# The group weights of dilated attention: in columns instead of rows, and spread by a float32r product

**Profile.** One profiled execution on the slowest core, in us unless ns is written; L12 is line 12 of the kernel. 1 busy time (PEld: TensorE's weight loads), 2 busy tenths in 40 slices (PEclk: granted clock), 3 DMA queues, 4 the chain that ended last, 5 costly groups with the idle time before them and its releaser, 6 DMA issues.

```text
span 3762.3 us, 37110 instructions
## 1 busy us (share of the span) xinstructions
PE 3440.9 (91%) x15602; PEld 2736.4 (73%) x15602; DVE 1340.2 (36%) x2144; ACT 1133.7 (30%) x1553; POOL 1221.5 (32%) x300
## 2 busy tenths in 40 slices
PE   7887899998977999999998789998999978769999
PEld 5654588886745788888886678887888866647887
DVE  4436541224256431222125541124221253573122
ACT  2234342322234432322223232223222232422222
POOL 4210044443300234444442334433444431014442
PEclk9987799999977899999999899999999999879999
DMA  3210033232200132333322223333433332013332
GB/s 118 63 52 1 12 101 101 90 101 68 68 30 1 57 101 90 101 90 92 108 82 80 87 68 93 98 95 112 129 95 97 87 105 85 1 39 91 100 97 72
DMA packets 462183, 296.77 MB, mean 79 GB/s; under 512 B 14330, under 2 KB 454192, under 8 KB 462016
## 3 DMA queue, kind: packets, MB, share of 16 engines
q1 hardware_dynamic: 453664, 277.09, 25.3%
q10 hardware_dynamic: 8352, 17.30, 1.3%
HBM read 285.97 MB, written 8.39 MB: 78 GB/s over the span
## 4 chain that ended last, share of the span: by engine, by line
PE 82%; DVE 13%; ACT 3%; issue 1%; POOL 0%; SPq 0%; DMA 0%; ACTq 0%; DVEq 0%
PE bank L473 24%; PE bank L474 24%; PE bank L475 24%; PE bank L313 9%; DVE x L778 1%; DVE ta L776 1%; DVE ta L539 1%; DVE ta L1160 1%; DVE xl L801 1%; POOL wlo L413 0%; DVE qkv L1950 0%; DVE ta L1947 0%; DVE sqacc L795 0%; DVE scr L1705 0%; DVE tb L1948 0%
## 5 line engine op out<-in xcount | busy, mean ns | idle before, releaser
L413 POOL TENSOR_TENSOR wlo<-raw,whi 128x2048 fp32r<-128x2048 f32 (+3 forms) x288 | 1209.2, 4199 | 2505.9 <-ACT whi L406 2505.9
L473 PE MATMUL bank<-xh,whi 128*128 128x512 f32 x2432 | 972.5, 400 | 69.3 <-DVE xl L801 38.3
L474 PE MATMUL bank<-xl,whi 128*128 128x512 f32 x2432 | 958.8, 394 | 0.0
L475 PE MATMUL bank<-xh,wlo 128*128 128x512 f32 x2432 | 958.1, 394 | 0.0
L406 ACT ACTIVATE whi<-raw 128x2048 fp32r<-128x2048 f32 (+3 forms) x288 | 503.6, 1749 | 685.3 <-PE bank L475 650.4
L473 PEld LDWEIGHTS bank<-xh,whi 128*128 128x128 f32 x2432 | 464.7, 191 | 186.0 <-POOL wlo L413 33.1
L475 PEld LDWEIGHTS bank<-xh,wlo 128*128 128x128 f32 x2432 | 463.4, 191 | 99.0
L474 PEld LDWEIGHTS bank<-xl,whi 128*128 128x128 f32 x2432 | 464.9, 191 | 93.2
L473 PE MATMUL bank<-ah,whi 128*128 128x512 f32 x1216 | 473.0, 389 | 0.0
L474 PE MATMUL bank<-al,whi 128*128 128x512 f32 x1216 | 473.0, 389 | 0.0
L475 PE MATMUL bank<-ah,wlo 128*128 128x512 f32 x1216 | 473.0, 389 | 0.0
(11 more groups left out here) (339 smaller groups left out, 3032.2 us busy)
## 6 DMA issues: line engine op xcount, KB each, us to landing
raw<-in_ffn_w_gate SPq DMA_DIRECT2D x88, 512.0 KB, 4.0
raw<-in_ffn_w_up SPq DMA_DIRECT2D x88, 512.0 KB, 5.3
raw<-in_w_up SPq DMA_DIRECT2D x64, 512.0 KB, 4.8
raw<-in_w_down SPq DMA_DIRECT2D x64, 512.0 KB, 4.9
raw<-in_w_in SPq DMA_DIRECT2D x56, 512.0 KB, 4.8
raw<-in_ffn_w_down SPq DMA_DIRECT2D x64, 384.0 KB, 4.0
raw<-in_ffn_w_down SPq DMA_DIRECT2D x64, 320.0 KB, 3.5
raw<-in_w_out SPq DMA_DIRECT2D x16, 512.0 KB, 4.4
```

The lines of the kernel that those rows point to most:

```text
L413: g.e.tensor_tensor(self.wlo[slot][:, 0:n], self.raw[slot][:, 0:n], self.whi[slot][:, 0:n].bitcast(F32), ALU.subtract).then_inc(self.lo_ma ...
L473: pe.e.matmul(bank, hi[:, at:at + P], xh, start=k == ks[0], stop=False)
L474: pe.e.matmul(bank, hi[:, at:at + P], xl, start=False, stop=False)
L475: last = pe.e.matmul(bank, lo[:, at:at + P], xh, start=False, stop=k == ks[-1])
```

**Old kernel.**

| | before |
|---|---|
| median of 3 executions | 3763.12 us (3759.39 to 3765.01) |
| the profiled execution's own time | 3763.62 us |
| its span | 3762.3 us |
| TensorE matmul busy | 3440.9 us (91%) |
| VectorE busy | 1340.2 us (36%) |
| ScalarE busy | 1133.7 us (30%) |
| end of the last attention item's last VectorE copy | 3287.07 us |
| first product with `w_o` | 3329.66 us |
| granted TensorE clock, 3287 to 3306 us | 0.59 |
| granted TensorE clock, 3306 to 3327 us | 0.50 |
| granted TensorE clock, 3338 to 3353 us | 1.00 |

**Task.**

```python
def dilated_window_attention(q, k, v, window, dilation):
    ...
    m = jnp.max(s, axis=-1, keepdims=True)
    p = jnp.exp(s - m)
    den = jnp.sum(p, axis=-1, keepdims=True)
    o = jnp.einsum('bnrhqk,bnkrhd->bnqrhd', (p / den).astype(v.dtype), vc)
    lse = (m + jnp.log(den))[..., 0]
    ...
    return o, lse

def dilated_mixer(h, cos, sin, w_q, k_sh, v_sh, w_o):
    ...
    for g, (window, dilation) in enumerate(ATTN_GROUPS):      # (128, 1), (512, 4), (2048, 16)
        o, l = dilated_window_attention(q[:, :, g], k_sh[:, :, g], v_sh[:, :, g], window, dilation)
        outs.append(o)
        lses.append(l)
    wts = jax.nn.softmax(jnp.stack(lses, axis=0), axis=0)
    o = jnp.sum(wts[..., None] * jnp.stack(outs, axis=0).astype(jnp.float32), axis=0).astype(h.dtype)
    return o.reshape(B, S, O_WIDTH) @ w_o
```

**Patch.**

`stats` is laid out with the group and the kind (maximum or sum) inside a block of tokens. Before the item (0, 2), when group 0 is through, TensorE, VectorE and TensorE again turn group 0's maxima and sums into the token order of the other two groups: four transposes, a copy of 16 x 512 that permutes, four transposes, and a copy of 128 x 64. The weights are then computed in columns (128 partitions, 4 blocks x 3 groups x 8 heads) with operations of 32 or 96 elements a partition. Four transposes turn them into 24 rows in one bank; ScalarE writes the rounded rows into partitions 0 to 23 of a float32r tile and VectorE the rests into partitions 32 to 55. Twelve float32r products with a 0/1 matrix of 56 rows, `wsel`, spread them. `wsel` is loaded from a new input (56 x 2048) by a DMA of ScalarE's queue at the start of stream 1, and rounded by ScalarE after that stream's first item.

```diff
     s, u = np.arange(P)[:, None], np.arange(P)[None, :]
     for n, b in enumerate(LEVELS):
         level[:, n] = (s // (2 * b) == u // (2 * b)) & (s // b % 2 == 0) & (u // b % 2 == 1)
-    return c.reshape(P, -1), sel.reshape(16, -1), freq, rot.reshape(P, -1), inv_count, level.reshape(P, -1)
+
+    wsel = np.zeros((56, 4, 4, P), np.float32)
+    for i in range(4):
+        for g in range(3):
+            for e in range(2):
+                for r in (0, 32):
+                    wsel[r + 8 * g + 2 * i + e, i, g, e * HD:e * HD + HD] = 1
+    return c.reshape(P, -1), sel.reshape(16, -1), freq, rot.reshape(P, -1), inv_count, level.reshape(P, -1), wsel.reshape(56, -1)
 
 
 BASE = 16512
...
     def dilated_parts(self, n):
         s, spare = lambda k: self.scr[:, k, :], lambda k: self.spare[:, k, :]
         wide = lambda t: t.rearrange("p a t -> p (a t)")
-        stats = spare(15)[:, 0:192].rearrange("p (k g b h) -> p k g b h", k=2, g=3, b=4)
+        stats = spare(15)[:, 0:192].rearrange("p (b g k h) -> p b g k h", b=4, g=3, k=2)
         if n == 0:
             return self.ta[1][:], self.tb[1][:], spare(10), [wide(self.spare[:, k:k + 2, :]) for k in (11, 13)], (4, 5, 6, 7), stats
         return self.ta[0][:], self.tb[0][:], s(8), [wide(self.scr[:, k:k + 2, :]) for k in (0, 2)], (0, 1, 2, 3), stats
...
             rounds = self.rounds(g)
             if old:
                 pe.wait_ge(a, a["turned", *old, len(self.rounds(old[1])) - 1, 1])
+            if it == REORDER_AT:
+
+                for j in range(4):
+                    m = self.stream_of[j, 0]
+                    pe.wait_ge(self.b_a[m], self.b_a[m]["exps", j, 0, 1, 1])
+                for b in range(NB):
+                    last = pe.e.transpose(s_banks[0][0:16, b * P:b * P + P], stats[:, b, 0].rearrange("p k h -> p (k h)"), self.c(C_IDENT))
+                last.then_inc(done.tick("stat rows"), 1)
+                yield
+                yield
+                pe.wait_ge(v, v["stat rows"])
+                for b in range(NB):
+                    last = pe.e.transpose(turn_bank[:, 16 * b:16 * b + 16], t1[0:16, b * P:b * P + P], self.const[0:16, C_IDENT, 0:16])
+                last.then_inc(done.tick("stat columns"), 1)
+                yield
+                pe.wait_ge(v, v["stats"])
             pe.wait_ge(self.tile_read, self.tile_read[first + 2 * g + i // 2])
             pair = self.reloaded[2 * g + i // 2]
             pe.wait_ge(pair, pair["all"])
...
             while self.unit <= first + 2 * g + i // 2:
                 yield
             q, k = [self.qkv[:, 12 * m + 4 * g + i, :] for m in range(2)]
+            self.stream_of[it] = n
+            if it == REORDER_AT:
+                yield
+                v.wait_ge(pe, pe["stat rows"])
+                v.e.tensor_copy(t1[0:16, :].rearrange("p (r j) -> p r j", r=4),
+                                s_banks[0][0:16, :].rearrange("p (j r) -> p r j", r=4)).then_inc(done.tick("stat rows"), 1)
+                yield
+                yield
+                v.wait_ge(pe, pe["stat columns"])
+                v.e.tensor_copy(stats[:, :, 0].rearrange("p b k h -> p b (k h)"), turn_bank[:, 0:64].rearrange("p (b c) -> p b c", b=NB)
+                                ).then_inc(done.tick("stats"), 1)
             yield
             for m, (u, scale) in enumerate(((q, HD ** -0.5), (k, 1.0))):
                 v.wait_ge(pe, pe["partner", *it, m])
...
         if n:
 
             a.wait_ge(self.tile_done, self.tile_done[first + 5])
+            a.e.dma_start(self.scr[0:56, 12:16, :].rearrange("p a t -> p (a t)"), self.dram["wsel"]).then_inc(self.w_landed.tick("wsel", by=16), 16)
         old = None
         while self.items:
             i, g = it = self.items.pop(0)
             while self.unit <= first + 2 * g + i // 2:
+                yield
+            if it == REORDER_AT:
+                yield
+                yield
                 yield
             yield
             a.wait_ge(pe, pe["tokens", *it])
...
                     a.e.activation(p_bufs[e][:, 4 * r * P:4 * r * P + w], bank[:, 0:w], ACT.Copy).then_inc(done.tick("turned", *it, r, e), 1)
                 yield
             yield
+            if n and not old:
+                a.wait_ge(self.w_landed, self.w_landed["wsel"])
+                a.e.activation(self.xl[0:56, 4:8, :], self.scr[0:56, 12:16, :], ACT.Copy).then_inc(self.w_a.tick("wsel"), 1)
             old = it
 
     def attention_b(self, queries, stream):
 
         first = PHASES["q"].first
-        self.items = [(i, g) for g in range(3) for i in range(4)]
+        self.items, self.stream_of = [(i, g) for g in range(3) for i in range(4)], {}
         self.unit = first
 
         def early():
...
         run(weave((early(), 1), (late(), 1)))
 
     def weight_parts(self):
-        s = lambda k: self.scr[:, k, :]
-        rows = [[s(4 + 3 * k + g)[0:8, :] for g in range(3)] for k in range(2)]
-        return rows, s(10)[0:8, :], s(11)[0:8, :]
+
+        spare = self.spare[:, 15, :]
+        stats = self.dilated_parts(0)[5]
+        top, z = [self.tiny[:, 32 * k:32 * k + 32].rearrange("p (b h) -> p b h", b=NB) for k in range(2)]
+        return stats[:, :, :, 0, :], stats[:, :, :, 1, :], top, z, spare[:, 192:288].rearrange("p (b g h) -> p b g h", b=NB, g=3)
 
     def pe_weights(self):
-        pe, done, v = self.pe, self.w_pe, self.w_v
-        stats = self.dilated_parts(0)[5]
-        rows, top, z = self.weight_parts()
+        pe, done, v, a = self.pe, self.w_pe, self.w_v, self.w_a
+        w = self.weight_parts()[4]
         for n in range(2):
             pe.wait_ge(self.b_v[n], self.b_v[n]["all out"])
-        for k in range(2):
-            for g in range(3):
-                bank = self.bank[2 + (3 * k + g) % 2]
-                if 3 * k + g >= 2:
-                    pe.wait_ge(v, v["row", 3 * k + g - 2])
-                for b in range(NB):
-                    last = pe.e.transpose(bank[0:8, b * P:b * P + P], stats[:, k, g, b, :], self.c(C_IDENT))
-                last.then_inc(done.tick("row", 3 * k + g), 1)
         pe.wait_ge(v, v["weights"])
+        for b in range(NB):
+            last = pe.e.transpose(self.bank[6][0:24, b * P:b * P + P], w[:, b].rearrange("p g h -> p (g h)"), self.c(C_IDENT))
+        last.then_inc(done.tick("rows"), 1)
+        pe.wait_ge(v, v["rest"])
+        pe.wait_ge(a, a["wsel"])
         for i in range(4):
             for g in range(3):
                 if 3 * i + g >= 4:
                     pe.wait_ge(v, v["used", 3 * i + g - 4])
-                self.mm(self.bank[2 + (3 * i + g) % 4][:], self.sel[0:8, i, :], rows[0][g]).then_inc(done.tick("spread", 3 * i + g), 1)
+                pe.e.matmul(self.bank[2 + (3 * i + g) % 4][:], self.xl[0:56, 4 + i, g * P:g * P + P], self.xl[0:56, 3, :],
+                            start=True, stop=True).then_inc(done.tick("spread", 3 * i + g), 1)
 
     def dve_weights(self):
         v, done, pe, a = self.v, self.w_v, self.w_pe, self.w_a
-        rows, top, z = self.weight_parts()
+        tops, sums, top, z, w = self.weight_parts()
+        rows = self.xl[:, 3, :]
         for n in range(2):
             v.wait_ge(self.b_v[n], self.b_v[n]["all out"])
-        for k in range(2):
-            for g in range(3):
-                src, dst = self.bank[2 + (3 * k + g) % 2][0:8, :], rows[k][g]
-                if g:
-                    src, dst = src.rearrange("p (r j) -> p r j", r=4), dst.rearrange("p (j r) -> p r j", r=4)
-                v.wait_ge(pe, pe["row", 3 * k + g])
-                v.e.tensor_copy(dst, src).then_inc(done.tick("row", 3 * k + g), 1)
+
+        for j in range(4):
+            m = self.stream_of[j, 2]
+            v.wait_ge(self.b_a[m], self.b_a[m]["exps", j, 2, 0, 1])
+        v.e.tensor_tensor(top, tops[:, :, 0], tops[:, :, 1], ALU.min).then_inc(done.tick(), 1)
         v.wait_ge(done, done.n)
-        v.e.tensor_tensor(top, rows[0][0], rows[0][1], ALU.min).then_inc(done.tick(), 1)
+        v.e.tensor_tensor(top, top, tops[:, :, 2], ALU.min).then_inc(done.tick(), 1)
         v.wait_ge(done, done.n)
-        v.e.tensor_tensor(top, top, rows[0][2], ALU.min).then_inc(done.tick(), 1)
+        v.e.tensor_tensor(w, top.unsqueeze(2).to_broadcast([P, NB, 3, 8]), tops, ALU.subtract).then_inc(done.tick("below"), 1)
+
+        v.e.memset(rows[0:32].bitcast(F32), 0.0).then_inc(done.tick("zeros"), 1)
+        v.wait_ge(a, a["exp"])
+        v.e.tensor_tensor(sums, w, sums, ALU.mult).then_inc(done.tick(), 1)
         v.wait_ge(done, done.n)
-        for g in range(3):
-            v.e.tensor_tensor(rows[0][g], top, rows[0][g], ALU.subtract).then_inc(done.tick("below", g), 1)
-        for g in range(3):
-            w, den = rows[0][g], rows[1][g]
-            v.wait_ge(a, a["exp", g])
-            if g == 0:
-                v.e.tensor_tensor(z, w, den, ALU.mult).then_inc(done.tick(), 1)
-            else:
-                v.e.tensor_tensor(den, w, den, ALU.mult).then_inc(done.tick(), 1)
```

(31 more changed lines are left out.)

**Estimate beforehand.** It took the stage from the last attention item to the output product as an unoverlapped chain of 42.5 us: 13.9 and 3.4 us saved, 17.3 together, less 3 for the turning, net 14.3, so 3749 us, range 3744 to 3755.

**Outcome.** Change in run time: -0.42%.

| | before | after |
|---|---|---|
| median, first comparison (5 executions each) | 3759.73 us (3759.39 to 3765.01) | 3743.52 us (3742.39 to 3751.61) |
| ratio, 95% interval | | 0.9958 [0.9945, 0.9971] |
| median, second comparison (7 and 4 executions) | 3765.53 us (3761.51 to 3770.58) | 3748.50 us (3746.74 to 3750.54) |
| ratio, 95% interval | | 0.9954 [0.9940, 0.9969] |
| profiled execution: its time, its span | 3763.62, 3762.3 us | 3751.61, 3750.2 us |

What follows compares the result with a forecast made beforehand.

Steps and rivals of the forecast that it cites:

- the cost of turning group 0's statistics: In the attention, on VectorE's chain: two copies and two TensorE round trips, about 2.5 us; 3 us taken with matrix rounding.
- What bounds the stage: Last attention item to first output-matrix product: nothing overlaps in 42.5 us, so the output product moves forward by the net gain.
- The first part of the stage: Turning rows and VectorE operations on the weights: 18.6 us before, about 4.7 us in columns, 13.9 us less.
- The seven small VectorE operations: On the weights in columns, 32 or 96 elements a partition: at most about 0.28 us each.
- The rounded copy and the rest: After the four transposes of the weights, ahead of the spread: about 0.69 us each.
- The second part: Twelve spread products: 23.9 us bound by TensorE before, then 20.5 us with VectorE as the limit, 3.4 us less.
- The gain of the stage: Between the last attention item and the first output-matrix product: 13.9 and 3.4 us less, together 17.3 us.
- rounding the 0/1 matrix: On ScalarE during the attention: holds that engine up to 1.9 us, mostly hidden.
- The way to the other side: Extra steps set the two streams out of step, one ending an item later alone: some 20 us, time about 3769 us.
- A low clock kept longer into the output product: TensorE's products with the output matrix after the stage: would cost a few us more.
- the net of 14.3 us: Whole kernel: the stage's 17.3 us less 3 us for the turning, giving 3749 us.

**Why the prediction was right and where it was wrong.**

The main cause of the measured gain is that the weights are computed in columns: with the columns kept and the float32 product put back, the kernel took 3750.01 us against 3765.53 us before, and the stage from the last attention item to the first product with `w_o` took 28.2 us in place of 42.6, so 14.4 us come from the columns; the float32r product brings 0.6 to 1.0 us more by the traces (27.6 and 27.2 us). Of the 14.4 us, 9.5 are VectorE operations on 32 or 96 elements a partition instead of 512, and 4.9 are less turning on the path.

The forecast was a gain of 14.3 us and a time of 3749 us; the medians are 3743.52 us and a gain of 16.2 us. The step that failed is the cost of turning group 0's statistics, put at 3 us and measured at about 0.3; the starting point was off besides.

- **What bounds the stage: right.** It was forecast that nothing overlaps there, so that a shorter stage moves all that follows. From `w_o` to the end of the span it is 432.6 us before and 432.1 and 431.1 us after: what the stage gives is kept.
- **The first part of the stage, from the last attention item to the first spread product, forecast at 4.7 us, measured at 5.8 and 5.4 (two traces): a little too small.** The seven small VectorE operations took 1.7 us, under the 2 us allowed. The rounded copy and the rest were priced at 0.69 us each, like operations that write contiguously, and took 1.05 and 1.04 us: both write every fourth element. The trace of before held that price, as the output copies of the attention have one shape and two ways of writing, every fourth element (L1970) and contiguous (L1968):

```profile
L1970 DVE COPY qkv<-bank 128x512 f32<-128x512 f32 x8 | 8.6, 1078 | 5.0 <-PE bank L313 4.6
...
L1968 DVE COPY qkv<-bank 128x512 f32<-128x512 f32 x4 | 2.8, 689 | 20.7 <-PE bank L313 20.7
```

- **The second part, the spread up to the first product with `w_o`, forecast at 20.5 us with VectorE as the limit, measured at 21.8: the limit was right, the size short.** Three of the four outputs take 5.1 to 5.2 us against the 4.9 forecast, as every hand-over between VectorE's own steps and to and from ScalarE adds some hundredths of a microsecond, up to 0.1. The last takes 5.5, with 0.40 us in which VectorE waits for nothing that the profile shows.
- **The gain of the stage, forecast at 17.3 us, is 15.0 and 15.4 us.**
- **The cost of turning group 0's statistics, forecast at 3 us: this step failed.** From the third item's copy to the last copy's end the attention took 99.6 us before, and 100.8, 100.05 and 98.95 us in three traces with the turning: 0.3 us more on average, 1.2 at most, with a scatter of 1.9. The forecast added the copies and round trips up as if they lengthened VectorE's path, about 2.5 us, and half a microsecond more for rounding the 0/1 matrix. With the turning alone left out, VectorE stood 4.52 us in that place waiting for TensorE, and in the changed kernel the turning's copies of 0.68 and 0.22 us run in that gap. With the matrix still loaded and rounded but the turning and its extra steps in the order of work left out, the attention took 99.7 us, so the rounding does not show either.
- **The way to the other side, one stream left alone with an item at the end for some 20 us, did not happen.** The extra steps did change the order, so that the streams end in pairs. With the steps and without the turning the attention took 101.3 us, with neither 99.7; these are single executions, and the clock was 0.52 in 4.4 us where the traces with the turning had 1.00, so no cost of the order is shown.
- **A low clock kept longer into the output product did not happen either.** The products with `w_o` ran at 0.50 for their first 5.0 us before, and for 4.6 and 2.9 us after.
- **The sum and the range.** The stage gave 2 us less than forecast and the turning took 2.7 us less, so the net of 14.3 us against 13.8 and 14.95 us, measured between the third copy and `w_o`, agrees by luck. The median of 3743.52 us lies 0.5 us below the range of 3744 to 3755 us and 5.5 us below the forecast. Of these, 3.4 us are the starting point: the range was laid around 3763.12 us, the median of three executions that spread over 5.6 us, as if it were exact, and with two more executions the same kernel's median was 3759.73 us. The other 2 us are the gain by the medians, 16.2 us, of which the path explains 14 to 15; the rest stays open. In the second comparison the kernel before took 3765.53 us and the changed one 3748.50, half a microsecond from the forecast, with a gain of 17.0 us and not 14.3: that closeness is luck too.

**What to carry to other kernels.**

The chain of dependent small operations here cost by the elements in each partition, 11.8 us with 512 elements on 8 partitions and 2.3 us with 32 or 96 on 128: put the data over all partitions before looking at the products that follow. Before a cost is added for work put into a busy stretch, look at the timeline in that very place for a wait of the engine that will do it. A faster product on the chain gains only the difference to the engine that becomes the limit next: here 23.9 us became 21.8 when VectorE took over, and 1.1 of those 2.1 us went into making the faster product's operands. Where a change is worth less than half a per cent, take the starting point with its scatter: two medians of the kernel before lay 5.8 us apart.

**What the runs showed of the hardware.**

- The direction of a permutation matters on VectorE. The copy of 16 x 512 that reads PSUM with a stride of four elements and writes contiguously took 0.67 to 0.68 us; copies that read PSUM contiguously and write SBUF with a stride of four took 1.05 to 1.12 us for 128 x 512, where the same shape read and written contiguously took 0.69, and ScalarE's strided write of 24 x 512 took 1.055 us.
- Reciprocal goes by elements in a partition: 3341 ns for 512 on 8 partitions, 353 ns for 32 on 128, with the same 4096 elements in all.
- Products that keep TensorE busy need not raise its clock. Windows of the changed kernel with the float32 product put back (stretch, its us, busy time of each engine, granted clock, DMA):

```profile
3289.50:3293.80 4.30, 0.60 (x4) 0.31 (x4) 2.11 (x8) 1.34 (x2) 0.00 (x0) 0.99 0.01 4
3293.80:3317.70 23.90, 20.84 (x24) 7.82 (x25) 16.41 (x25) 3.45 (x5) 0.00 (x0) 0.50 0.00 0
...
3326.00:3341.00 15.00, 14.28 (x64) 11.48 (x63) 9.56 (x13) 7.50 (x9) 5.65 (x3) 1.00 0.49 135
```

The clock was at 0.99 ahead of the spread, fell to 0.50 (1.2 GHz) as it began, and stayed there through 20.84 us of products in 23.9; in the dense products that followed it was at 1.00. The Trainium skill, "TensorE: Matmul & The Clock Gate", section "Part 1: The HAM clock gate", says that the throttled state is the default and that activity releases it; in this stretch the activity of these products did not. With the float32r product the clock in the spread was 0.50 as well, with TensorE busy for 7.9 of 22 us, and there it costs little, since VectorE is the limit: in that stretch VectorE waited 0.9 us for these products.
